# Norm weights and reciprocal roots moved off the rows: the residual is transposed as it is

## What was changed

The residual `h` is transposed unnormed, tile by tile, with the first half of its columns already transposed inside the last output matmuls and the second half inside the first matmuls of the next stage. The norm's weight of a feature is a column per transposed tile (`gcol`) and multiplies in the split. The reciprocal root of a token multiplies behind the projections: as a row spread over all partitions (`rstd_bc`, made by a matmul of ones with a diagonal) for q, k and the gate, where features lie on partitions, and as a scale per partition for v and for the dense down projection's sum. The copies of q and k move from ScalarE to VectorE. In the dense mixer only the gate is scaled ahead of the silu; the other factor waits until the down projection's output is added. At the router the logits stay unscaled (their order is the same), the root steps are put between the routing steps, ScalarE makes `hn` without the weights for the gather, and the weights multiply at the split of the gathered tokens. Memsets and the router's load move ahead into the stick-breaking stage. The last norm is unchanged.

```diff
+        def gain_column(n, k):
+            at_ = (n % 2) * 2 * KT + (n // 2) * KT + k
+            return gcol[:, at_:at_ + 1]
+
+        def x_bank(n, k):
+
+            return bank[(4, 0)[n % 2] + k % SK][:, 0:T]
+
+        RSTD_BANK = (2, 2, 5)
...
-            def x_hi_parts():
-                for b in range(4):
+            def x_hi_tiles(n, tiles):
+
+                for k in tiles:
                     c[s_xT].step()
                     act.wait_ge(s_xT, c[s_xT].now())
-                    nc.scalar.activation(
-                        x_hi[:, 2 * b:2 * b + 2].rearrange("p k t -> p (k t)"), bank[b][:, :],
-                        ACT.Copy).then_inc(s_xhi, c[s_xhi].step())
+                    nc.scalar.activation(x_hi[:, k], x_bank(n, k), ACT.Copy,
+                                         scale=gain_column(n, k)).then_inc(s_xhi, c[s_xhi].step())
...
                 act.wait_ge(s_xT, c[s_xT].now())
                 nc.scalar.activation(dst, bank[(4, 6, 4, 2)[b]][:, :], ACT.Copy).then_inc(s_xhi, c[s_xhi].step())
+            act.wait_ge(s_gcolT, 1)
+            nc.scalar.activation(gcol[:, :], bank[3][:, 0:4 * KT], ACT.Copy).then_inc(s_gcol, 1)
+            act.wait_ge(s_gcol, 1)
+            x_hi_tiles(0, range(KT))
+            ahead()
             for t in range(TT):
                 act.wait_ge(s_x[t], 16)
                 for half in range(2):
                     ins = sum_squares(half, t)
             ins.then_inc(s_ssq, 1)
             ahead()
-            x_hi_parts()
-            ahead()
-
-
-            def keep_unit(dst, scale):
-
-                done.step()
+
+
+            def keep_v(dst, n):
+
+                done.step(3)
                 act.wait_ge(s_free, done.now())
-                nc.scalar.activation(dst, bank[(done.n - SPLIT - 1) % 2][:, :], ACT.Copy,
-                                     scale=scale).then_inc(s_qkv, c[s_qkv].step())
+                act.wait_ge(s_bc, n)
+                for t in range(TT):
+                    ins = nc.scalar.activation(dst[:, t * QN:(t + 1) * QN],
+                                               bank[(done.n - SPLIT - 1) % 2][:, t * QN:(t + 1) * QN],
+                                               ACT.Copy, scale=rstd[:, t:t + 1])
+                ins.then_inc(s_v, 1)
...
-            x_hi_parts()
+            x_hi_tiles(1, range(SK))
+            squares(1)
+            x_hi_tiles(1, range(SK, KT))
             def gate(j):
-                done.step(2)
-                act.wait_ge(s_free, done.now())
+                done.step(4)
                 for half in range(2):
-                    if j >= 1:
-                        act.wait_ge(s_gu, 2 * j + half - 1)
-                    nc.scalar.activation(f_sg[:, half], bank[4 + half][:, :], ACT.Silu).then_inc(s_silu, 1)
-                done.step(2)
+                    act.wait_ge(s_gs, 2 * j + half + 1)
+                    nc.scalar.activation(f_sg[:, half], f_sg[:, half], ACT.Silu).then_inc(s_silu, 1)
...
+            def root_step():
+
+                i = steps.n % ROOT_STEPS
+                if i:
                     dve.wait_ge(s_nstep, steps.now())
-
-                link(nc.vector.scalar_tensor_tensor(out=total[:, :], in0=ssq[:, 0], scalar=D * EPS, in1=ssq[:, 1],
-                                                    op0=ALU.add, op1=ALU.add))
...
+            def make_rstd(n):
                 dve.wait_ge(s_ssq, n + 1)
-                inverse_root()
-                dve.wait_ge(s_gain, 16 * (n + 1))
+                for _ in range(ROOT_STEPS):
+                    root_step()
+                dve.wait_ge(s_nstep, steps.now())
+
+            def rstd_diagonal():
+                for t in range(TT):
+                    ins = nc.vector.tensor_scalar(hn[:, 0, t * P:(t + 1) * P], ident[:, :], rstd[:, t:t + 1], None,
+                                                  ALU.mult)
+                ins.then_inc(s_diag, 1)
+
+            def keep_rstd_row(n):
+                dve.wait_ge(s_bcT, n + 1)
+                nc.vector.tensor_scalar(rstd_bc[:, :], bank[RSTD_BANK[n]][:, 0:T], 1.0, None,
+                                        ALU.mult).then_inc(s_bc, 1)
+                dve.wait_ge(s_bc, n + 1)
+
...
-            def x_lo_parts():
-                for b in range(4):
-                    k = slice(2 * b, 2 * b + 2)
+            def x_lo_tiles(n, tiles):
+                for k in tiles:
                     c[s_xhi].step()
                     dve.wait_ge(s_xhi, c[s_xhi].now())
-                    nc.vector.tensor_tensor(x_lo[:, k].rearrange("p k t -> p (k t)"), bank[b][:, :],
-                                            x_hi[:, k].rearrange("p k t -> p (k t)").bitcast(F32),
-                                            ALU.subtract).then_inc(s_xlo, 1)
-
-            def add_chunk(ch, banks):
-
-                done.step()
+                    nc.vector.scalar_tensor_tensor(out=x_lo[:, k], in0=x_bank(n, k), scalar=gain_column(n, k),
+                                                   in1=x_hi[:, k].bitcast(F32), op0=ALU.mult,
+                                                   op1=ALU.subtract).then_inc(s_xlo, 1)
+
+            def add_part(ch, t, banks, scaled=False):
+
+                if t == 0:
+                    done.step()
                 cols = slice(ch * SN, (ch + 1) * SN)
-                if ch == 1:
+                if ch == 1 and t == 0:
                     c[s_first].step()
                     dve.wait_ge(s_first, c[s_first].now())
-                for t in range(TT):
-                    if ch == 0 or t == 1:
-                        dve.wait_ge(s_free, done.now())
-                    nc.vector.tensor_tensor(h[:, t, cols], h[:, t, cols], bank[banks[t]][:, :],
-                                            ALU.add).then_inc(s_h, 1)
+                else:
+                    dve.wait_ge(s_free, done.now())
+                if scaled:
+                    ins = nc.vector.scalar_tensor_tensor(out=h[:, t, cols], in0=bank[banks[t]][:, :],
+                                                         scalar=rstd[:, t:t + 1], in1=h[:, t, cols], op0=ALU.mult,
+                                                         op1=ALU.add)
+                else:
+                    ins = nc.vector.tensor_tensor(h[:, t, cols], h[:, t, cols], bank[banks[t]][:, :], ALU.add)
+                ins.then_inc(s_h, 1)
+
+            def keep_features(dst, scale):
+
+                done.step()
+                dve.wait_ge(s_free, done.now())
+                nc.vector.scalar_tensor_tensor(
+                    out=dst, in0=bank[(done.n - SPLIT - 1) % 2][:, :].rearrange("p (a t) -> p a t", a=2),
+                    scalar=scale, in1=rstd_bc[:, :].unsqueeze(1).to_broadcast([P, 2, T]), op0=ALU.mult,
+                    op1=ALU.mult).then_inc(s_qk, 1)
...
                                         ALU.subtract).then_inc(s_xlo, 1)
             nc.vector.sem_inc(s_split, RAW)
-            norm()
+            dve.wait_ge(s_gcol, 1)
+            x_lo_tiles(0, range(KT))
             ahead()
-            x_lo_parts()
             ahead()
+            make_rstd(0)
+            rstd_diagonal()
...
                 for u in range(DIL_UNITS):
                     if q < QUARTERS:
                         ahead()
+                        if q == 0 and u == 0:
+                            keep_rstd_row(0)
+                        if u % 3 < 2:
+                            keep_features((a_qT, a_kT)[u % 3][:, q % 2, u // 3].rearrange("p (a t) -> p a t", a=2),
+                                          (DH ** -0.5, 1.0)[u % 3])
+                        else:
+                            done.step()
                     if q == 0:
...
                         ahead()
             y_lo_parts()
             ahead()
-            done.step(QUARTERS * DIL_UNITS + OUT_SLABS - 2)
-            add_chunk(0, (0, 1))
-            add_chunk(1, (4, 6))
-
-
-            norm()
-            x_lo_parts()
+            done.step(OUT_SLABS - 2)
+            add_part(0, 0, (0, 1))
+            add_part(0, 1, (0, 1))
+            add_part(1, 0, (4, 6))
+            x_lo_tiles(1, range(2))
+            add_part(1, 1, (4, 6))
+            x_lo_tiles(1, range(2, SK))
             ahead()
+            x_lo_tiles(1, range(SK, KT))
+            make_rstd(1)
+            rstd_diagonal()
+
+            def scale_gate(j):
+                done.step(2)
+                dve.wait_ge(s_free, done.now())
+                for half in range(2):
+                    nc.vector.tensor_tensor(f_sg[:, half].rearrange("p (a t) -> p a t", a=2),
+                                            bank[4 + half][:, :].rearrange("p (a t) -> p a t", a=2),
+                                            rstd_bc[:, :].unsqueeze(1).to_broadcast([P, 2, T]),
+                                            ALU.mult).then_inc(s_gs, 1)
...
+                ahead()
+                ahead()
                 gated(j)
             for _ in range(2 * DOWN_GROUPS - 1):
                 ahead()
```

(261 more changed lines are left out.)

57 lines of the change are left out of this document (22 added, 35 removed).

## What the kernel has to compute

```python
def rmsnorm(x, g):
    y = x * rsqrt(mean(x * x, -1) + 1e-6)
    return y * g

h = x
hn = rmsnorm(h, mix_norm[0]); h = h + dilated_mixer(hn, dil_w_in, dil_w_out)      # w_in 1024 x 9216
hn = rmsnorm(h, ffn_norm[0]); h = h + swiglu(hn, ffn_w_gate_up, ffn_w_down)        # 1024 x 7168, 3584 x 1024
hn = rmsnorm(h, mix_norm[1]); h = h + stick_breaking_mixer(hn, sb_w_qkv, sb_w_out) # 1024 x 3072
hn = rmsnorm(h, ffn_norm[1]); h = h + moe_swiglu(hn, router, gate_up, down)        # 8 experts, top 2
out = rmsnorm(h, final_norm)

def swiglu(hn, w_gate_up, w_down):
    g, u = split(hn @ w_gate_up)
    return (silu(g) * u) @ w_down
```

## Baseline

| what | value |
|---|---|
| time, median of 3 runs | 1787.97 us (1786.81 to 1788.47) |
| profiled execution | 1788.15 us, span 1786.1 us |
| busy: TensorE, VectorE, ScalarE | 1733.1 us (97%), 1256.3 us (70%), 1060.5 us (59%) |
| chain that ended last: TensorE | 95% of the span |
| granted clock of TensorE, mean | 0.988 |
| norms: first `hn` row tile at | 9.6, 354.1, 601.1, 751.5, 1780.1 us |

### Profiler output for the unedited kernel

One profiled execution on the slowest core, in us unless ns is written; L12 is line 12 of the kernel. 1 busy time (PEld: TensorE's weight loads), 2 busy tenths in 40 slices (PEclk: granted clock), 3 DMA queues, 4 the chain that ended last, 5 costly groups with the idle time before them and its releaser, 6 DMA issues.

```text
span 1786.1 us, 25142 instructions
## 1 busy us (share of the span) xinstructions
PE 1733.1 (97%) x9766; PEld 1493.2 (84%) x9766; DVE 1256.3 (70%) x984; ACT 1060.5 (59%) x925; POOL 57.6 (3%) x87
## 2 busy tenths in 40 slices
PE   7999999899999899889999999999999999999997
PEld 7999998699998888678888888888888888888885
DVE  5444454554444544578899899898888988988997
ACT  4444444444443455457677677677776776777775
POOL 1000000011110011100000000000000000000000
PEclk9999999999999999989999999999999999999998
DMA  9533432255555433259999999999999999999992
GB/s 332 182 122 119 133 125 98 71 200 178 178 189 189 148 129 113 84 204 361 342 361 360 346 353 366 343 351 348 352 362 338 362 362 342 359 361 342 353 365 93
DMA packets 255372, 460.72 MB, mean 258 GB/s; under 512 B 7104, under 2 KB 56256, under 8 KB 255312
## 3 DMA queue, kind: packets, MB, share of 16 engines
q1 hardware_dynamic: 254560, 457.21, 72.8%
q0 software_dynamic: 752, 2.65, 0.4%
HBM read 458.78 MB, written 1.05 MB: 257 GB/s over the span
## 4 chain that ended last, share of the span: by engine, by line
PE 95%; DVE 2%; ACT 1%; issue 1%; DMA 1%; DVEq 0%; SPq 0%; ACTq 0%
PE bank L1146 92%; PE bank L1516 1%; PE bank L1281 1%; PE bank L1246 1%; ACT w_hi L471 1%; DMA raw<-in_dil_w_in 1%; ACT hn L478 0%; DVE w_lo L754 0%; DVE newton L775 0%; DVE a_s L856 0%; DVE hn L791 0%; DVE nmax L861 0%; ACT a_s L529 0%; ACT a_pT L539 0%; DVE rstd L779 0%
## 5 line engine op out<-in xcount | busy, mean ns | idle before, releaser
L754 DVE TENSOR_TENSOR w_lo<-raw,w_hi 128x2048 fp32r<-128x2048 f32 x436 | 998.0, 2291 | 342.8 <-ACT w_hi L471 338.8
L471 ACT ACTIVATE w_hi<-raw 128x2048 fp32r<-128x2048 f32 x436 | 835.3, 1916 | 359.8 <-PE bank L1146 355.4
L1146 PE MATMUL bank<-w_hi,g_hi 128*128 128x512 f32 x896 | 356.9, 398 | 1.6 <-DVE g_lo L1032 1.6
L1146 PE MATMUL bank<-w_lo,g_hi 128*128 128x512 f32 x896 | 351.2, 392 | 0.0
L1146 PE MATMUL bank<-w_hi,g_lo 128*128 128x512 f32 x896 | 349.3, 390 | 0.0
L1146 PE MATMUL bank<-x_hi,w_hi 128*128 128x256 f32 x960 | 275.2, 287 | 1.8 <-DVE x_lo L800 1.8
L1146 PE MATMUL bank<-x_hi,w_lo 128*128 128x256 f32 x960 | 272.8, 284 | 0.0
L1146 PE MATMUL bank<-x_lo,w_hi 128*128 128x256 f32 x960 | 272.6, 284 | 0.0
L1146 PEld LDWEIGHTS bank<-w_lo,g_hi 128*128 128x128 f32 x896 | 168.2, 188 | 38.3
L1146 PEld LDWEIGHTS bank<-w_hi,g_hi 128*128 128x128 f32 x896 | 168.5, 188 | 35.1 <-issue 1.8
L1146 PEld LDWEIGHTS bank<-w_hi,g_lo 128*128 128x128 f32 x896 | 168.5, 188 | 35.0
(11 more groups left out here) (180 smaller groups left out, 1612.1 us busy)
## 6 DMA issues: line engine op xcount, KB each, us to landing
raw<-in_moe_w_gate_up SPq DMA_DIRECT2D x224, 1024.0 KB, 5.3
raw<-in_moe_w_down SPq DMA_DIRECT2D x112, 1024.0 KB, 5.1
raw<-in_dil_w_in SPq DMA_DIRECT2D x36, 1024.0 KB, 5.0
raw<-in_ffn_w_gate_up SPq DMA_DIRECT2D x28, 1024.0 KB, 5.1
raw<-in_ffn_w_down SPq DMA_DIRECT2D x14, 1024.0 KB, 5.0
raw<-in_sb_w_qkv SPq DMA_DIRECT2D x12, 1024.0 KB, 5.1
raw<-in_dil_w_out SPq DMA_DIRECT2D x4, 1024.0 KB, 4.9
raw<-in_sb_w_out SPq DMA_DIRECT2D x4, 1024.0 KB, 5.0
```

The source lines that it names most:

```text
L471: nc.scalar.activation(w_hi[:, b], raw[:, a], ACT.Copy).then_inc(s_hi, c[s_hi].step())
L754: nc.vector.tensor_tensor(w_lo[:, b], raw[:, a], w_hi[:, b].bitcast(F32), ALU.subtract).then_inc(s_split, c[s_split].step())
L1146: return nc.tensor.matmul(*a, **k)
```

## Forecast, written ahead of the run

TensorE, busy for 97% of the span, was taken to bound the kernel. Savings of 13 + 5.4 + 2.5 less 3.3 and 2.2 make 15.4 us, giving 1772.5 us, range 1767 to 1779.

## Measured

New time over old: 1.0048, so close to no change.

The changed kernel takes 1795.9 us (median of five executions, 1795.47 to 1797.87) against 1787.97 us before (of five too): ratio 1.0048, interval 1.0035 to 1.006. It is 0.5% slower, a small loss but clear of the noise, where 1772.5 us was forecast. The profiled execution took 1795.9 us, its span is 1793.9 us.

What follows compares the result with a forecast made beforehand.

Steps and rivals of the forecast that it cites:

- TensorE at the three later norms: Second and third norm and router: 13 us of waits saved, plus 5.4 and 2.5 us, less 3.3 us of new work.
- 13 us of waits: Three later norms: of about 16.7 us waiting for normed rows, all but 0.7, 0.7 and 2.5 us go.
- 5.4 us of transposes: Three later norms: eight of sixteen transposes move inside running matmuls, where eight take 0.88 us; 1.8 us saved three times.
- 2.5 us of slow clock: Three later norms: the first matmuls behind the transposes, slow before the change, give another 2.5 us.
- 3.3 us of new work: Cost: three row broadcasts of the root (0.5 us each), root steps in the routing (1.2), expert tokens split by tile (0.6).
- The router: Last of the three later norms: 2.5 us of waiting left, as squares and splits of the last tiles stay in the way.
- The start: First norm: root and diagonal delay the third weight split to about 28 us, the third unit to near 31.3; 2.2 us lost.
- a gain of up to 0.7 us: Start: the first matmul waits for the weights, not for the norm, so it gains at most 0.7 us.
- The way to the other side: Nearly every unit: 32 scaled q and k copies on VectorE delay TensorE 0.6 us each, 19 us, about 1792; chance of slower 0.03.

## Review

### Why the prediction was wrong

**The main cause.** The change made the kernel 7.9 us slower (1795.9 against 1788.0 us) because it put two small tiles (128 and 1024 bytes per partition) where the norm weights had 4096, and so moved the stationary tiles (those that TensorE's weight loads read) of the dense down projection, the attention output and the experts by 2944 bytes in SBUF: the distance from the split weights, the moving operand of these matmuls, to them went from 192 to 64 bytes modulo 256, and each 512-column matmul from 229.0 to 233.3 ns, start to start. The experts have 4,032 of them, which makes 17.3 us; they took 1014.1 and not 995.5 us, 18.6 us more, of which some 1.5 us is a lower clock at their start. The 336 of the dense down projection add 1.5 us. Without this the change is a gain of 11 us. A padding of 128 bytes in front of these tiles, with no other edit, brings the changed kernel to 1776.9 us (19.0 us less), and the same padding takes the kernel before to 1806.9 us. Moving every tile by 128 bytes leaves it at 1796.9 us, moving the split weights alone brings 1773.3 us: it is the distance to the split weights that counts, not an address.

**The step that failed.** The forecast let the change act at the four norms only and took all other matmuls at the pace of before. It put the effect of moved tiles at nothing and gave no reason, although the list of tiles shows that everything behind the norm weights moves. The runs showed 19.0 us in its place, more than the whole gain that was forecast (15.4 us). The trace of before held only small signs of it: neighbours in one stream stood 226, 229 and 232 ns apart, and 40 matmuls whose stationary tile lay at a distance of 128 stood 232.5 ns apart.

**TensorE at the three later norms: about right in the sum.** The forecast had 17.6 us net at the three: 13 us of waits, 5.4 us of transposes, 2.5 us of slow clock, less 3.3 us of new work. In the trace the gap between the kernels goes from 4.5 us late after the dilated attention (the same piece of the chain starts at 333.54 and not 329.05 us) to 0.4 us late at the end of the dense down projection, where its 336 matmuls lost 1.5 us by their pace (336 times 4.4 ns): 5.6 us won at the first of the three norms. Then to 7.1 us early at the last attention heads (733.4 against 740.5 us), 7.5 us won at the second; then to 10.8 us early at the experts, 3.7 us won at the router. Sum 16.8 us. The trace gives what each norm won and not the waits, transposes and clock apart. Eight transposes inside running matmuls took 0.87 us, as the forecast had it.

**The router: too hopeful.** The first half of the transposes waits there for the residual (1.1 us) and the second half for the splits of the first (1.1 us), then the squares of four tiles stand on ScalarE in front of the last four splits, and the root steps stretch the routing (3.1 us of waiting for the chosen experts, 2.6 before). The tokens' split in four pieces makes TensorE wait 2.6 us and not 1.6. The clock still fell (0.80 granted over these 27 us), and in the profiled execution the lower level reached into the experts: their first 68 matmuls took 17.66 us, and 15.88 us in the run with 128 bytes of padding.

**The start: a loss as forecast, but twice the size.** 2.2 us lost were forecast, 4.5 us were measured. The root and the diagonal do stand between the second weight split and the distance work, as forecast. Missed was what comes ahead: the load of the norm weights takes until about 7.2 us, the tiles of `x` are split behind it, ScalarE starts on the first weights at 12.96 us and not 10.84, and the sums of squares then stand in front of its second weight slab. TensorE's first projection starts at 17.24 us and not 15.83, where a gain of up to 0.7 us was forecast. This is read from the chain; no run took the load or the order on ScalarE out.

**The way to the other side: not what happened.** Scaled copies of q and k on VectorE were feared to hold TensorE at nearly each unit, for 19 us. TensorE waited 1.2 us for one such copy, at the start, and not again for any that the list of waits shows. That the kernel came out slower does not bear out this fear: it came by another road.

**The sum.** With the padding that gives back the old distances from the split weights to the tiles of the dense mixer and the experts, the changed kernel took 1776.9 us: a gain of 11.2 us, where 15.4 us were forecast, and inside the range of 1767 to 1779. Most of the 4.2 us between lie at the start (2.3 us) and at the norms (0.8 us). Two other placements came nearer to 1772.5 us, but by luck: with 1773.3 us the one that moved the split weights, which also made the products of 256 columns quicker than before (118.7 ns and not 119.9), with 1771.7 us the one that made the distance 0 (227.9 ns for 512 columns). The forecast had no term for either. The Trainium skill (TensorE: Matmul & The Clock Gate, Back-to-back issue gap) says that in a real kernel the spacing of matmuls is set by the weight load and the matmul together; the runs agree in so far as the spacing changed when the tiles that the weight loads read moved and the ones that the matmuls read did not, though each load shows 188 ns at either spacing. The same section of the Trainium skill gives 131 ns as a sustained figure for 512 columns and about 216 ns for a matmul by itself; in this kernel's float32r streams 227 to 233 ns were measured, and the measurement decides.

### What to carry to other kernels

A change that adds or removes a tile moves all tiles behind it, and that alone moved this kernel by 1%. So compare the start-to-start time of matmuls that the change doesn't touch before explaining a result; if it moved, pad the layout back to the old distance modulo 256 and time again. In a kernel bound by TensorE the four placements of the stationary tiles against the moving ones in steps of 64 bytes are worth a run each: here they span 1771.7 to 1795.9 us.

### What the runs showed of the hardware

- In this kernel the pace of float32r matmuls of 512 columns went with the distance of the stationary tile to the moving one modulo 256 bytes: 227.9, 233.3, 232.5 and 229 ns at 0, 64, 128 and 192. For 256 columns it was 118.7 ns at a distance of 128 and 119.9 at 0, so the order of the distances isn't the same. No run varied the period of 256 bytes by itself, but the runs bear it out: distances that differ by 11 times 256 bytes (the kernel before, and the changed one with 128 bytes of padding in front of the tiles of the dense mixer and the experts) both gave 229 ns, and distances that differ by 128 gave 229 and 233.3 ns. The distance does not say all: the few 512-column matmuls with `x`, at distance 0 too, took 229.1 to 229.5 ns and not 227.9. What inside TensorE or SBUF makes the difference stays open: the runs show where it comes from, not how. Stationary and moving tiles were also always read while ScalarE and VectorE wrote the split weights, and no run took that away.
- The Trainium skill (SBUF — State Buffer, Operand start alignment) says that an operand of 4-byte elements may start at any multiple of 4 bytes. All starts here are multiples of 64, so the rule allows each; the times above show that allowed starts aren't equally quick.
- Where TensorE's waits at a stage's boundary went, its granted clock no longer fell: 0.89 and 0.76 around the second and third norm before, 1.00 and 1.00 after, with 10.92 of 16 and 8.83 of 14 us busy before and 15.98 of 16 and 13.79 of 14 us after.
